# The last attention's probability rows turned by DMA transfers instead of TensorE, with three smaller moves

**Profile.** One profiled execution on the slowest core, in us unless ns is written; L12 is line 12 of the kernel. 1 busy time (PEld: TensorE's weight loads), 2 busy tenths in 40 slices (PEclk: granted clock), 3 DMA queues, 4 the chain that ended last, 5 costly groups with the idle time before them and its releaser, 6 DMA issues.

```text
span 1835.4 us, 30672 instructions; the slowest of 8 cores (1827.3 to 1835.4 us)
## 1 busy us (share of the span) xinstructions
PE 1747.2 (95%) x9534; PEld 878.0 (48%) x9712; DVE 1058.3 (58%) x1977; ACT 730.8 (40%) x1571; POOL 239.6 (13%) x456
## 2 busy tenths in 40 slices
PE   6999999999999999999999988999989999899996
PEld 2444544444544444444645544544454555544442
DVE  1135456557555676556767677664666777626345
ACT  1114333344422332253444444435345665523332
POOL 2111111111111111111111110111110000011110
PEclk9999999999999999999999999999999999999998
DMA  9999998899889899999878967979974555589994
GB/s 161 168 169 158 189 174 139 155 200 164 133 137 151 137 172 185 161 199 167 136 121 142 149 110 136 180 131 201 167 119 79 84 93 92 109 147 151 153 171 99
DMA packets 85596, 270.08 MB, mean 147 GB/s; under 512 B 9408, under 2 KB 12480, under 8 KB 85440
## 3 DMA queue, kind: packets, MB, share of 16 engines
q0 software_dynamic: 67056, 234.45, 80.3%
q1 hardware_dynamic: 18384, 33.64, 5.9%
HBM read 485.70 MB, written 16.78 MB: 274 GB/s over the span
## 4 chain that ended last, share of the span: by engine, by line
PE 84%; DVE 6%; issue 4%; ACT 3%; DMA 3%; DVEq 0%; POOL 0%; ACTq 0%; POOLq 0%
PE scr L573 36%; PE pb L573 36%; DMA ring<-wpk 3%; PE pb L704 3%; PE scr L652 2%; PE pb L731 2%; PE scr L686 2%; PE pb L652 1%; ACT P L878 1%; DVE bm L1126 1%; PE scr L625 1%; PE pb L726 1%; PE scr L688 1%; ACT tb L822 0%; DVE tb L977 0%
## 5 line engine op out<-in xcount | busy, mean ns | idle before, releaser
L573 PE MATMUL pb<-xb,ring 128*128 128x512 bf16 x2429 | 569.5, 380 | 13.4 <-DVE tb L977 3.4
L573 PE MATMUL scr<-xb,ring 128*128 128x512 bf16 x2126 | 497.8, 382 | 29.1 <-POOL kmT L1279 13.5
L1265 POOL DMA_DIRECT2D ring<-wpk x440 | 233.8, 532 | 1539.8 <-PE scr L573 562.2
L573 PEld LDWEIGHTS pb<-xb,ring 128*128 128x128 bf16 x2496 | 237.6, 98 | 277.5 <-issue 16.1
L573 PEld LDWEIGHTS scr<-xb,ring 128*128 128x128 bf16 x2176 | 211.0, 98 | 275.6 <-issue 38.2
L573 PE MATMUL pb<-hF,ring 128*128 128x512 bf16 x779 | 178.1, 379 | 1.2
L573 PE MATMUL scr<-hF,ring 128*128 128x512 bf16 x779 | 177.1, 379 | 1.7 <-DVE hF L1208 0.9
L831 ACT ACTIVATE tb<-xf 128x512 f32<-128x512 f32 x80 | 50.5, 632 | 230.2 <-DVE xf L1015 196.5
L573 PEld LDWEIGHTS scr<-hF,ring 128*128 128x128 bf16 x796 | 76.7, 98 | 89.4 <-issue 2.9
L573 PEld LDWEIGHTS pb<-hF,ring 128*128 128x128 bf16 x804 | 77.1, 98 | 86.6
L878 ACT ACTIVATE P<-scr,bias 128x256 bf16<-128x256 f32 (+1 forms) x240 | 89.4, 481 | 72.2 <-DVE bias L1148 64.1
(11 more groups left out here) (145 smaller groups left out, 1841.3 us busy)
## 6 DMA issues: line engine op xcount, KB each, us to landing
ring<-wpk POOLq DMA_DIRECT2D x440, 512.0 KB, 9.9
spill<-xf SPq DMA_DIRECT2D x32, 256.0 KB, 15.9
xf<-xT SPq DMA_DIRECT2D x3, 2048.0 KB, 32.2
hF<-spill SPq DMA_DIRECT2D x24, 256.0 KB, 12.8
outT<-xf SPq DMA_DIRECT2D x24, 256.0 KB, 10.0
xb<-xT POOLq DMA_DIRECT2D x3, 1024.0 KB, 14.9
xf<-xT SPq DMA_DIRECT2D x8, 256.0 KB, 8.4
KT<-spill SPq DMA_DIRECT2D x8, 256.0 KB, 5.3
```

What stands on the lines that cost most here:

```text
L573: ins = e.matmul(pbk[b][:, :], lhsT=w[:, c0:c0 + 128], rhs=rhs(i), start=(opens and i == 0), stop=(closes and i == last), skip_group_check ...
L1265: e.dma_start(out=ring[slot][:], in_=src).then_inc(*landed("slot%d" % slot, gi))
```

**Old kernel.**

| what | before |
|---|---|
| median of 3 runs (lowest to highest) | 1836.33 us (1836.16 to 1837.79) |
| the profiled execution's own time | 1836.96 us |
| its span on the slowest core | 1835.4 us |
| PE (TensorE matmul) busy | 1747.2 us, 95% |
| VectorE busy | 1058.3 us, 58% |
| ScalarE busy | 730.8 us, 40% |
| share of TensorE in the chain that ended last | 84% |

**Computes.**

```python
# per head: 8 heads of 128, 2048 positions, key blocks of 256
k_mean = mean of each key block
gate   = q . k_mean                      # only blocks before the query's own
sel    = top_k(gate, 3)
s      = scores of the 3 selected blocks and the own block (causal inside it)
p      = softmax(s)
out    = p @ v
y_attn = out @ w_proj_attn
```

**Modification.** For t = 3 the transposes T on TensorE and the copies TD and TA are gone. In their place SyncE issues one transfer with transpose per row (TM), from the whole row of P to PT, as soon as the last exponential of the row is there; EX of the row after next waits for it, and so does PV. Behind the last row, the gate matmuls (GA) now stand ahead of the steps of the last two rows rather than behind them, and the last row's filling work is kept back on ScalarE and VectorE until the second of those steps. In chunks 2 and 3 the block selection (GS) stands after the second matmul group of the values, not behind all eight. The table of Tanh is loaded by a small activation (PT) behind the statistics of most norms. Norm pieces among a row's filling work go to the row's end. The bank left by T is used by the filling matmuls, and SyncE follows PLAN.

```diff
@@ -210,6 +210,11 @@
     return 0, w, 128 * (s % together(t))
 
 
+def by_dma(t):
+
+    return t in (3,)
+
+
 def turns_of(t, s):
     n = row_chunks(t, s)
     return [range(c, min(c + 8, n)) for c in range(0, n, 8)]
@@ -223,7 +228,7 @@
 def with_norm(units, t, li, at, step, rows=True):
 
 
-    pieces = {at: [("LM", t, li)], at + 1: [("LR", t, li)]}
+    pieces = {at: [("LM", t, li)], at + 1: [("LR", t, li)] + [("PT",)] * (t < 3 and (t, li) != (2, 2))}
     for c in range(8):
         pieces.setdefault(at + 2 + c * step, []).append(("LX", t, li, c))
         if rows:
@@ -273,12 +278,14 @@
 
     rows = rows_of(t)
     fill = fill_of(t)
-    weight = [11 if u[0] == "D" else 0 if u[0][0] == "L" else 8 for u in fill]
+    weight = [11 if u[0] == "D" else 0 if u[0][0] == "L" or u[0] == "PT" else 8 for u in fill]
     total = sum(weight)
     done = 0
     out = []
 
     def turned(p, half):
+        if by_dma(t):
+            return []
         if half and len(turns_of(t, p[2])) == 1:
             return []
         return [("T",) + p + (half,), (("TD",) if half == 0 else ("TA",)) + p]
@@ -295,24 +302,31 @@
         return [("OT",) + p] + ([("AO", t, p[1], p[2] // 2)] if p[2] % 2 == 1 else [])
 
     def scaled(p):
-        return [("SC",) + p] if t < 3 else []
+        return [("SC",) + p] + ([("TM",) + p] if by_dma(t) else []) if t < 3 else []
 
     p = pp = None
     for r, (h, s) in enumerate(rows):
         mine = []
-        while fill and (done < total * (r + 1) / len(rows) or fill[0][0][0] == "L"):
+        while fill and (done < total * (r + 1) / len(rows) or fill[0][0][0] == "L" or fill[0][0] == "PT"):
             done += weight.pop(0)
             mine.append(fill.pop(0))
         row = (t, h, s)
+        norms = [u for u in mine if u[0][0] == "L" or u[0] == "PT"]
+        mine = [u for u in mine if u not in norms]
         n = len(mine)
         cuts = (n + 2) // 3, (2 * n + 2) // 3
         if t in (0, 3) and any(u[0] == "D" for u in mine):
             cuts = 0, 1 if t == 0 else 2
-        A, B, C = mine[:cuts[0]], mine[cuts[0]:cuts[1]], mine[cuts[1]:]
+        A, B, C = mine[:cuts[0]], mine[cuts[0]:cuts[1]], mine[cuts[1]:] + norms
         out += [("S",) + row + (0,), ("S",) + row + (1,), ("RM",) + row + (0,), ("RM",) + row + (1,)]
         if t == 3:
             out += A + (turned(p, 0) if p else []) + (product(pp) if pp else []) + [("EX",) + row + (0,), ("EX",) + row + (1,)]
-            out += [("E" if kept_back(u) else "EV",) + u for u in A] + B + (turned(p, 1) if p else []) + (back(pp) if pp else []) + C
+            out += [("TM",) + row] if by_dma(t) else []
+            if r == len(rows) - 1:
+                kept, A2 = [("E",) + u for u in A + B + C if u not in norms], []
+            else:
+                kept, A2 = [], [("E" if kept_back(u) else "EV",) + u for u in A]
+            out += A2 + B + (turned(p, 1) if p else []) + (back(pp) if pp else []) + C
             pp, p = p, row
             continue
         out += A + (product(pp) if pp else []) + [("EX",) + row + (0,), ("EX",) + row + (1,)]
@@ -321,7 +335,7 @@
         out += turned(p, 1) if p else []
         out += (scaled(row) if t > 0 else []) + C
         pp, p = p, row
-    last = [product(pp) + turned(p, 0), back(pp) + turned(p, 1), product(p), back(p)]
+    last = [product(pp) + turned(p, 0), back(pp) + turned(p, 1) + (kept if t == 3 else []), product(p), back(p)]
     return out + fill, last
 
 
@@ -337,7 +351,7 @@
         kqv = [("K", t, h) for h in range(NH)] + [("Q", t, h) for h in range(NH)]
         kqv += [("V", t, i, sp) for i in range(4) for sp in range(2)]
         if t >= 2:
-            kqv.append(("GS", t))
+            kqv.insert(2 * NH + 2, ("GS", t))
         if t > 0:
             kqv = with_norm(kqv, t - 1, 1, 3, 2)
         else:
@@ -349,7 +363,7 @@
         gp = [(k, t, c, u) for (k, c, u) in GP_ORDER]
         tail = []
         for x in last:
-            tail += x + [gp.pop(0)]
+            tail += [gp.pop(0)] + x if t == 3 else x + [gp.pop(0)]
         if t < 3:
             gp = with_norm(gp, t + 1, 0, 0, 2)
         out += tail + gp
@@ -415,7 +429,7 @@
 SIGNALS = ["mm", "silu", "gh", "hid", "resid", "sq", "acc", "lnd", "xc", "msq", "rstd", "xhat", "xbn", "xfn", "kt", "ks", "km", "qv",
            "vva", "vvd", "gsel", "bmax", "negm", "bias", "expp", "psc", "ta", "td", "rec", "dv", "ao", "cvh", "halo_in", "ub",
            "halo_out", "tapa", "tap", "co", "sga", "gy", "mrg", "setup", "cons", "lntab", "xca", "xcd", "xfl", "vecl", "identl", "tril", "pastl"] + \
-          ["xbl%d" % t for t in range(1, NT)] + ["xq%d" % c for c in range(8)] + ["slot%d" % i for i in range(NSLOT)] + \
+          ["xbl%d" % t for t in range(1, NT)] + ["xq%d" % c for c in range(8)] + ["slot%d" % i for i in range(NSLOT)] + ["tm0", "tm1"] + \
           ["spw%d" % c for c in range(8)] + ["rl%d" % c for c in range(8)] + ["st%d" % c for c in range(8)]
 
 
@@ -716,6 +730,9 @@
                     ph, ps = rows_of(t)[r - g]
                     e.wait_ge(*at("ao", t, ph, ps // max(2, g)))
                 for x in range(s - g + 1, s + 1):
+                    if by_dma(t):
+                        e.wait_ge(*at("tm%d" % (x % 2), t, h, x))
+                        continue
                     e.wait_ge(*at("td", t, h, x))
                     if len(turns_of(t, x)) > 1:
                         e.wait_ge(*at("ta", t, h, x))
@@ -786,7 +803,7 @@
                 elif kind == "GS":
                     gate_scores(*x[1:])
                 elif kind == "X":
-                    banks["all"] = {None: [0, 1, 2, 3, 6, 7], 0: [2, 3, 6, 7], 1: [2, 3, 6, 7], 2: [3, 6, 7], 3: [6, 7]}[x[1]]
+                    banks["all"] = {None: [0, 1, 2, 3, 6, 7], 0: [2, 3, 6, 7], 1: [2, 3, 6, 7], 2: [3, 6, 7], 3: [4, 6, 7]}[x[1]]
                 elif kind == "S":
                     scores(*x[1:])
                 elif kind == "T":
@@ -870,7 +887,10 @@
                 e.wait_ge(*at("bias", t, h, s))
                 if r >= 2 and half == 0:
                     ph, ps = rows[r - 2]
-                    e.wait_ge(*at("mm", "T", t, ph, ps, len(turns_of(t, ps)) - 1))
+                    if by_dma(t):
+                        e.wait_ge(*at("tm%d" % (r % 2), t, ph, ps))
+                    else:
+                        e.wait_ge(*at("mm", "T", t, ph, ps, len(turns_of(t, ps)) - 1))
                 for i, (k0, n, blk, part) in enumerate(row_exps(t, s)):
                     if part == half:
                         b = negm[r % 2][:, 0:1] if t < 2 else bias[r % 2][:, blk:blk + 1]
@@ -944,6 +964,8 @@
                     square("D", x[1], x[2], x[3])
                 elif kind == "W":
                     square("W", x[1], 0, x[2])
+                elif kind == "PT":
+                    e.activation(out=epst[:, 1:2], in_=epst[:, 0:1], func=AF.Tanh).then_inc(*sig("lntab"))
                 elif kind == "PL":
                     e.activation(out=epst[:, 1:2], in_=epst[:, 0:1], func=AF.Ln).then_inc(*sig("lntab"))
                 elif kind == "LM":
@@ -1302,10 +1324,24 @@
             def load_x(t):
                 e.dma_start(out=xf[:].rearrange("p (c s) -> p c s", c=8), in_=xTv[:, :, t * T:(t + 1) * T]).then_inc(*landed("xfl", t))
 
-            def spill_out(t):
-                for c in range(8):
-                    e.wait_ge(*at("xfn", t, 0, c))
-                    e.dma_start(out=spill[t][c], in_=norm_row(t, c)).then_inc(*landed("spw%d" % c, t))
+            def spill_out(t, c):
+                e.wait_ge(*at("xfn", t, 0, c))
+                e.dma_start(out=spill[t][c], in_=norm_row(t, c)).then_inc(*landed("spw%d" % c, t))
+
+            def turn(t, h, s):
+                r = 4 * h + s
+                g = together(t)
+                n = row_chunks(t, s)
+                if t == 3:
+                    e.wait_ge(*at("expp", t, h, s, len(row_exps(t, s)) - 1))
+                else:
+                    e.wait_ge(*at("psc", t, h, s))
+
+                last = r - 2 if t == 3 else 4 * h - 5 if t == 0 else r - s % g - 1
+                if s % g == 0 and last >= 0:
+                    ph, ps = rows_of(t)[last]
+                    e.wait_ge(*at("mm", "PV", t, ph, ps))
+                e.dma_start(out=pt(t, h, s, 0, n), in_=P[r % 2][:, 0:128 * n], transpose=True).then_inc(*landed("tm%d" % (r % 2), t, h, s))
 
             def spill_in(t):
                 for c in range(8):
@@ -1316,26 +1352,26 @@
                 e.dma_start(out=xf[:, c * T:(c + 1) * T], in_=xTv[:, c, 0:T]).then_inc(*landed("xq%d" % c))
             e.dma_start(out=vec[:], in_=vecd).then_inc(*landed("vecl"))
             e.dma_start(out=past[:].rearrange("p a b c -> p (a b c)"), in_=cstd[:, 256:320]).then_inc(*landed("pastl"))
-            spill_out(0)
-            for c in range(8):
-                e.wait_ge(*at("spw%d" % c, 0))
-            load_x(1)
-            for t in range(1, NT):
-                e.wait_ge(*at("mm", "D", t, 1, 7, 1))
-                spill_in(t - 1)
```

(33 more changed lines are left out.)

**Predicted.** A row of the last chunk's attention was taken as bound by TensorE's queue and the loop from maxima to maxima. Rows 20 us, ends about 6 and chunk 2's selection perhaps 1 made 27 us: 1810 us, between 1790 and 1843.

**Outcome.** The kernel now needs 3.4% more time.

| what | before | after |
|---|---|---|
| median of 4 runs each (lowest to highest) | 1837.06 us (1836.16 to 1875.39) | 1900.07 us (1896.05 to 2154.36) |
| ratio, 95% interval | | 1.0337 (1.0314 to 1.0361) |
| the profiled execution's own time | 1836.96 us | 1901.02 us |
| its span on the slowest core | 1835.4 us | 1899.5 us |
| spans of the eight cores | 1827.3 to 1835.4 us | 1853.5 to 1899.5 us |

The change makes the kernel 3.4% slower, and the cores, which stood 8 us apart, now stand 46 us apart.

The account below looks back on a forecast made before the run.

Parts of the forecast that it names:

- What bounds a row: Last chunk's attention: a row falls from about 7.6 to 7.0 us, 0.6 us less, 20 us over 32 rows.
- TensorE's own queue: Last chunk's attention: TensorE is nearly full, with about 35.5 us of transposes, some 1.1 us a row, to be removed.
- the loop: Last chunk's attention: from a row's maxima over exponentials and next scores to the next maxima, 6.3 us; will end many rows.
- the forecast's 6.5 us: Last chunk's attention: TensorE's share of a row once the transposes are gone, just above the 6.3 us from maxima to maxima.
- the forecast's sum: Whole kernel: 20 us from the rows, about 6 us at their ends, perhaps 1 us from chunk 2's earlier selection; 27 us.
- The ends: Start and end of last chunk's attention: waits of 2.48 and 3.58 us shrink, about 6 us; chunk 2's selection perhaps 1 us.
- The landing: Last chunk's rows: a transfer has some 8 us before its product; a 512 KB panel landed in 5.4 us; hidden if it fits.
- The other side: Last chunk's rows: landings of 12 us or more, rows about 8.5 us, kernel about 1857 us; slower by over 0.2%: 0.23.

**Why the prediction was wrong.**

**The cause.** The kernel became slower because the transposing transfers and the weight panels, which share the core's 16 DMA engines, hold each other up, and TensorE and ScalarE wait for the landing. On the slowest core TensorE stood 73.2 us for transfers, and the 31 steps from the first row to the last took 69.6 us longer. From issue to landing a transfer takes about 4.2 us when almost no panel is in flight, and 12.1 us at the median, 35.4 at the most, when panels fill its first 4 us. With the panels cut to 16 of their 2048 columns (their matmuls kept), all transfers landed within 6.2 us, TensorE waited 0 us for them, and the kernel took 1815.67 us; with full panels it took 1900.07. Cutting the panels of the rows with TensorE doing the turning changed nothing (1830.76 against 1830.06 us), so the panels mattered through the transfers alone. A plain copy in the transfer's place, beside full panels, took 1828.97 us, so it is the turning and the panels together. What inside the DMA engines holds them up stays open.

**What bounds a row: nearly right.** The forecast named TensorE's own queue, with 1.1 us a row of transposes in it, and behind it the loop from a row's maxima over its exponentials to the next scores, and wanted 0.6 us a row, 20 us in all. With the panels cut and landings out of the way a row took about 7.16 us, against 7.63 to 7.73 before and 7.61 with TensorE turning, the small moves kept and the rows' panels cut. So the transfers alone were worth 0.45 us a row, or 31 steps x 0.45 = 14 us, and the small moves the rest. TensorE was then busy for 6.3 to 6.5 us a row, near the forecast's 6.5 us (three cores, 1400 to 1550 us), and what ate the difference is the loop that the forecast named: TensorE stood 12 to 13 us for exponentials between 1380 and 1570 us, where it had stood 4.6 between 1380 and 1590 before. With the collisions gone the whole change gained 19.4 us (1835.07 to 1815.67), where the forecast's sum was 27.

**The ends: right, a little large.** The forecast wanted 7 us from the earlier block selection and table and from the gate matmuls ahead of the last products. With the turning left on TensorE and all else of the change kept, the kernel took 1830.06 us against 1835.76, so 5.7 us. Most of it lies behind the last row (234.1 to 234.5 us to the end, against 237.9 to 239.0), where TensorE no longer stands 3.6 us and then takes 1.78 us for 15 matmuls that now take 1.01.

**The landing: the step that failed.** The forecast set the room for a landing at some 8 us, put beside it a ring panel of the same size that landed in 5.4 us, and went on: "If it fits, it is hidden." It said that a turning transfer may need more and that no row showed one. The room was about right (in the changed kernel no landing under 7.5 us was waited for on any core), and the landing alone, 4.2 us, fits it almost twice. But the panel's 5.4 us was taken from a stretch in which almost only panels were on the wire, and the transfer was to share that wire: the DMA share there was 0.46 to 0.56 before, which can look like room. The forecast never asked what the two do to each other. Meeting, they moved less than either alone: from 1454 to 1472 us 0.59 MB of transfers and 1.25 MB of panels, 102 GB/s together, where a transfer alone went at some 210 GB/s and panels alone at 149 (before, from 1700 to 1750 us, with the engines full). At those rates the bytes would have taken 11 us, and they took 18. And it fed on itself: a late landing ran into the next row's transfer, and of the transfers with panels through their first 4 us, those behind another took 13.9 us at the median, the others 8.9.

**The other side was named, and sized too small.** The forecast's way to slower was a landing of 12 us or more, a row of 8.5 us and 1857 us. The path is the one that came, though TensorE waited at 13 of the worst core's products and not at every one, and why a landing should take so long the forecast didn't say. But it reckoned with one landing for all rows, while the measured ones ran from 3.8 to 35.4 us by what they happened to meet, and a kernel on eight cores takes the time of the unluckiest: spans of 1853.5 us on the best core, near that figure, and 1899.5 on the worst, where a row took 9.93 us. Waits of that length also cost clock: on the worst core the granted clock was 0.80 to 0.90 in each 50 us from 1450 to 1600 us, where the profile of before shows 1.00.

**Could the two be kept apart?** An estimate leaves it open. Before, panels took 50.9% of the engines' time over 238 us, 39 panels, so 3.1 us each with all 16 engines, and with 1.25 panels a row 3.9 us. A transfer alone took 59.6% of the engines' time over 4 us, so 2.4 us, and landed in 4.2 us. The engines' own time, 6.3 us, would fit into the 7.2 us that a row takes without collisions; with panels held back from a transfer's issue to its landing it is 8.1 us, which doesn't fit. This wasn't run.

**Alone and in company.** A turning transfer alone landed in 4.0 us, a plain copy alone in 3.8; beside panels the one landed in 12.9 us at the median, the other in 6.6. The Trainium skill, Advanced Engine Details and Errata, section X-Bar Transpose (TRN2), says that "TRN2 transpose DMAs are as fast as regular DMAs"; the runs agree for a transfer alone and disagree beside other traffic. The Trainium skill, DMA: Bandwidth & Descriptors, Rules for kernel authors, says that a transpose next to ordinary DMAs needs nothing; it says so where it tells which transposes must be ordered, and these runs show that for time the two can't simply be set side by side.

**What to carry to other kernels.**

A transfer's price is its landing beside what else is on the DMA engines in that stretch, not its landing alone and not another transfer's row; where a stream of weights runs, look for how the two land together before moving work from an engine to a transfer. A DMA share of one half is no promise of room. Where the work of a row waits on a landing, reckon with the longest landing on the unluckiest core, not with the median.

**What was not expected of the hardware.**

Transposing transfers and panels together cost more than their sum: in one stretch of 18 us they moved 102 GB/s, less than either moves alone (some 210 and 149 GB/s), and the two panels issued in it landed in 17.7 us at the median, against 5.4 before the change. The DMA engines count as busy meanwhile, with 14 to 60 GB/s in many slices, so a row of full digits isn't a full wire. A plain copy in as many packets does far less of this: in the rows the queue of the copies took 26.0% of the engines' time over 250 us, and that of the turning transfers 55.8% over 320 us (some spilled rows are in both). What holds the engines the trace doesn't tell, and no run here was made to find it. The issue of a transfer is held up as well: 12.06 us on SyncE in a collision, 1.5 us at the least, on the slowest core.
